# A two-layer fp32 trunk: W1 and conv input products with stationary weights and paired high and low activations

### Which function is being tuned?

```python
def reference(x, c, mod_w, mod_b, ...):
    cond = jax.nn.silu(c)
    for i in range(2):
        mod = (cond @ mod_w[i] + mod_b[i])[:, None, :]          # 2048 -> 6 * 2048
        sh_m, sc_m, g_m, sh_f, sc_f, g_f = jnp.split(mod, 6, axis=-1)
        h = x * (1.0 + sc_m) + sh_m
        y = stick_breaking_attention(h, ...) if i == 0 else short_conv_mixer(h, ...)
        x = layer_norm(alpha * x + (1.0 + g_m) * y, ln_g[i, 0], ln_b[i, 0])
        h = x * (1.0 + sc_f) + sh_f
        y = jnp.square(jax.nn.relu(h @ w1[i] + b1[i])) @ w2[i] + b2[i]   # 2048 -> 8192 -> 2048
        x = layer_norm(alpha * x + (1.0 + g_f) * y, ln_g[i, 1], ln_b[i, 1])
    return x
# short_conv_mixer: (b, c, u) = split(h @ w_in, 3); b * causal_depthwise_conv3(c * u) @ w_out
```

### What was edited?

1. 41 groups (W1 without the first group of each layer, conv input without its first) run with the weights stationary. `h_high` and `h_low` lie side by side in `h_split`; for each weight tile of 128 x 128 one matmul of `w_high` streams 512 columns (256 of high, 256 of low activations), one of `w_low` streams the 256 high columns. The group uses four banks out of six that rotate; ScalarE copies the right half of each bank (with W1's bias), VectorE adds the left half and, for W1, does the squared ReLU. The output has features on the partitions, without transposes.
2. Modulation blocks past the first two are summed by eight transposes and a VectorE reduction, gates as before; there is one accumulator instead of two.
3. The first modulation block is two half blocks (256 columns each of shift and scale), x is loaded and turned first for 512 columns, the rest among the Q and K products, and the first three Q groups take their first chunks ahead of the second half block.
4. Gate rows and rows of b2 are loaded later, during the groups behind a norm.

```diff
+            def feature_group(w, hook=None):
+                for j in range(NCH):
+                    pe.wait_ge(raw_used, w * NCH + CREDIT_RAW + j + 1)
+                    for m in range(GT):
+                        if j == 0:
+                            pe.wait_ge(banks_free, bank_free(w, m))
+                        dst, c = bank[BANKS_OF[w][m]], slice(m * P, (m + 1) * P)
+                        for kk in range(CK):
+                            k = CK * j + kk
+                            pe.matmul(dst[:, :], w_high[:, j % SLOTS, kk, c], h_split[:, k].rearrange("p s t -> p (s t)"),
+                                      start=k == 0, stop=False, skip_group_check=True)
+                            ins = pe.matmul(dst[:, T:2 * T], w_low[:, j % SLOTS, kk, c], h_high[:, k, :],
+                                            start=False, stop=k == KT - 1, skip_group_check=True)
+                        if j == NCH - 1 and m < GT - 1:
+                            ins.then_inc(feat_mult, 1)
...
-                            group(wf + g, g % 2, h_high, h_low, None,
-                                  (lambda: turn(uf + g - 1, (g - 1) % 2, rows_loop)) if g else None)
+                            feature_group(wf + g, (lambda: turn(U_MLP[layer], w0, rows_loop)) if wf + g == w0 + 1 else None)
...
+    ROTATING = [0, 1, 2, 3, 5, 6]
...
+            def empty_low(w):
...
+                for m in range(GT):
...
+                    src = bank[BANKS_OF[w][m]][:, T:2 * T]
...
+                        ins = act.activation(low_part[:, m, :], src, ACT.Identity, scale=1.0, bias=vec[:, at:at + 1])
+                    ins.then_inc(low_out, 1)
...
+            def evict(w, dst):
+                for m in range(GT):
+                    dve.wait_ge(low_out, GT * FEATURED[w] + m + 1)
+                    dve.tensor_tensor(dst[:, m, :], low_part[:, m, :], bank[BANKS_OF[w][m]][:, 0:T], ALU.add
+                                      ).then_inc(banks_free, 1)
+                if not W_CIN <= w < W_COUT:
+                    dve.wait_ge(banks_free, RELEASED[w])
+                    dve.scalar_tensor_tensor(out=feat, in0=feat, scalar=0.0, in1=feat, op0=ALU.max, op1=ALU.mult
+                                             ).then_inc(squared, 1)
...
             def sum_mod(b):
-                pe.wait_ge(mod_comb, b + 1)
+                pe.wait_ge(mod_chain, block_chained(b))
+                acc = mod_acc[:, b % 2, :]
...
+                elif b > 1:
...
+                    for t in range(WT):
+                        dst = turned_sums(b)[t // GT][:, t % GT * P:(t % GT + 1) * P]
+                        ins = pe.transpose(dst, acc[:, t * P:(t + 1) * P], ident[:])
                 else:
-                    for t in range(WT):
-                        ins = pe.matmul(mod_ps[:, t:t + 1], mod_acc[:, 0, t * P:(t + 1) * P], ones[:, 0:1],
+                    for t in range(WT // 2):
+                        ins = pe.matmul(mod_ps[:, t:t + 1], acc[:, t * P:(t + 1) * P], ones[:, 0:1],
                                         start=True, stop=True)
...
-            load_tiles(0, KT)
-            for n in range(N_HEADS + AHEAD):
+            x_rows = x[0].rearrange("(t p) d -> p t d", p=P)
+            load_tiles(0, RING)
+            sp_.dma_start(res[:, :, 0:GC], x_rows[:, :, 0:GC]).then_inc(x_in, 16)
+            load_tiles(RING, PAIRS)
+            load_chunk(0)
+            load_tiles(PAIRS, PAIRS + 2)
+            for n in range(1, FIRST_STEP):
                 load_chunk(n)
+                load_tiles(PAIRS + n + 1, PAIRS + n + 2)
...
             sum_mod(0)
+            for p in range(LEADING):
+                start_rows(p, 0)
+            sum_mod(1)
+            for p in range(LEADING):
+                start_rows(p, 1)
```

More of the change, by code:

```diff
@@ L95, in block_of, with reduced @@
     def block_of(unit, half=HALVES - 1):
-        return QUARTERS + HALVES * UNIT_ORDER.index(unit) + half
+        return STARTS + HALVES * UNIT_ORDER.index(unit) + half
     def is_gate(b):
-        return b >= QUARTERS and unit_of(b)[0] in GATES
+        return b >= STARTS and unit_of(b)[0] in GATES
+    def reduced(b):
+        return sum(not is_gate(i) for i in range(2, b + 1))
     def mods_written(b):
-        return 2 * QUARTERS + sum(not is_gate(i) for i in range(QUARTERS, b + 1))
+        return 2 * STARTS + sum(not is_gate(i) for i in range(STARTS, b + 1))
@@ L104, in build_trunk, with chained, tile_loaded, block_chained @@
+    def chained(i):
+        if i < START_TILES:
+            return i // PAIRS * PART_OPS + 2 * (i % PAIRS + 1)
+        return 2 * PART_OPS + i - START_TILES + 1
+    def tile_loaded(i):
+        return 16 * sum(2 if s < START_TILES else 1 for s in range(i % RING, i + 1, RING))
+    def block_chained(b):
+        return PART_OPS * (b + 1) if b < 2 else chained(KT * b - 1)
     AHEAD = 4
     N_V, N_O, N_HEADS, N_MLP0 = W_V * NCH, W_O * NCH, W_O * NCH + SLOTS, W_MLP[0] * NCH
-    TILES_FIRST = KT + AHEAD
+    LEADING = 3
@@ L120, in tiles_early, with featured, bank_free, norm_banks @@
         return (1, 1, 2)[(n - N_HEADS - 10) % 3] if n < N_HEADS + 22 else 0
+    def featured(w):
+        layer = int(w >= W_MLP[1])
+        if W_CIN <= w < W_COUT:
+            return w > W_CIN
+        return w > W_MLP[layer] and (layer == 1 or w < W_CIN) and (w - W_MLP[layer]) % (2 * NG) < NG
+    ROTATING = [0, 1, 2, 3, 5, 6]
+    BANKS_OF = [[2 * (w % 2), 2 * (w % 2) + 1] for w in range(W_O)]
+    RELEASED = [CREDIT_BANKS + BANK0 + w + 1 for w in range(W_O)]
+    turn_at = 0
+    for w in range(W_O, W_END):
+        width = GT if featured(w) else TT
+        BANKS_OF.append([ROTATING[(turn_at + i) % len(ROTATING)] for i in range(width)])
+        RELEASED.append(RELEASED[-1] + (GT if featured(w) else 1))
+        turn_at += width
+    FEATURED = [sum(featured(v) for v in range(w)) for w in range(W_END)]
+    def bank_free(w, i):
+        v = max((v for v in range(w) if BANKS_OF[w][i] in BANKS_OF[v]), default=W_O - 1)
+        return RELEASED[v - 1] + BANKS_OF[v].index(BANKS_OF[w][i]) + 1 if featured(v) else RELEASED[v]
+    def norm_banks(n):
+        busy = BANKS_OF[W_TAIL[n] + NG - 1] + BANKS_OF[W_TAIL[n] + NG]
+        return [b for b in ROTATING if b not in busy] + [7, 4]
     H_HIGH_ORDER = [(0, 0), (0, 1), (0, 2), (1, 0), (1, 1), (1, 2), (0, 3), (1, 3)]
@@ L135, in build_trunk @@
                          (W_MLP[1] * NCH + 12, W_MLP[1] * NCH + 160, UNITS + GATE_F)):
-        first, last, free = done, (block_of(unit) + 1) * KT, 0
+        first, last, free = done, block_of(unit) * KT, 0
         TILES_OF += [0] * (n0 - len(TILES_OF))
@@ L208, in build_trunk @@
         stats = sb("stats", [P, TT, NG, 6])
+        sums = sb("sums", [P, WT])
         moments = sb("moments", [P, TT, 2])
@@ L216, in build_trunk, with turned_sums, start_ps, x_in_ps @@
         o_ps = [bank[2][:, 0:T], bank[3][:, 0:T]]
-        x_ps = [bank[5], bank[6], bank[7], bank[4]]
-        gate_ps = [bank[6], bank[7]]
+        x_ps = [[bank[b] for b in norm_banks(n)] for n in range(LNS - 1)]
+        gate_ps = [bank[4], bank[7]]
+        def turned_sums(b):
+            return bank[4], bank[1 if b == HEADS_BLOCK else 7]
+        c_ps = bank[5][:, 0:KT]
+        def start_ps(p):
+            return (bank[5], bank[6]) if p == LEADING - 1 else (bank[2 * (p % 2)], bank[2 * (p % 2) + 1])
+        def x_in_ps(b):
+            return bank[b] if b < TT else bank[7]
+        def h0_rows(b):
+            return stage[:, 0, b * GT // 2:(b + 1) * GT // 2] if b < 2 else stage[:, (b - 1) % 2]
         LEAD = 3
         STEPS = HEADS + 3
+        c_in = sem("c_in")
+        c_turned = sem("c_turned")
         small_in = sem("small_in")
@@ L462, in _, with empty_x @@
             act.activation(vec[:, V_CW:V_ALL], bank[6][:, 0:V_ALL - V_CW], ACT.Copy).then_inc(turned_out, 1)
[L463 to L467, removed]
+            def empty_x(b):
+                g, t = divmod(b, TT)
                 act.wait_ge(turned, 5 + b + 1)
                 act.activation(x_t[:, GT * g:GT * (g + 1), toks(t)],
-                               bank[b % 4][:, :].rearrange("p (k t) -> p k t", k=GT), ACT.Copy
+                               x_in_ps(b)[:, :].rearrange("p (k t) -> p k t", k=GT), ACT.Copy
                                ).then_inc(turned_out, 1)
+            for b in range(TT):
+                empty_x(b)
             def load_gate(n):
@@ L481, in load_rows, with load_y, load_later @@
                 act.dma_start(b_dst, ln_b[n // 2, n % 2].partition_broadcast(P)).then_inc(rows_in, 16)
-            def load_y(layer):
-                for t in range(TT):
-                    act.dma_start(y_tok[:, t, :], mlp_b2[layer].partition_broadcast(P)).then_inc(y_in, 16)
+            def load_y(layer, t):
+                act.dma_start(y_tok[:, t, :], mlp_b2[layer].partition_broadcast(P)).then_inc(y_in, 16)
+            def load_later(n, g):
+                if g == 1:
+                    load_gate(n + 1)
```

(104 more changed lines are left out.)

301 lines of the change are left out of this document (182 added, 119 removed).

### Where does the old version spend its time?

How to read it: one execution, slowest core, us unless ns; L and a number is a source line. 1 busy time by engine, 2 the same in 40 slices (tenths; PEclk the granted TensorE clock), 3 DMA queues, 4 the chain that set the end, 5 groups by cost and what they waited for, 6 DMA issues and landing times.

```text
span 2338.3 us, 28116 instructions
## 1 busy us (share of the span) xinstructions
PE 2256.4 (96%) x10981; PEld 1899.6 (81%) x10981; DVE 1677.2 (72%) x1671; ACT 1138.3 (49%) x1424; POOL 25.7 (1%) x55
## 2 busy tenths in 40 slices
PE   3999999999999999999999999999999999999997
PEld 3999877777888888888878888887788888888885
DVE  6888988868777776777877798776765555555556
ACT  2677454365445435435545444436544544543642
POOL 0000011000000000000000000000000000000000
PEclk7999999999999999999999999999999999999998
DMA  9999997778888888887858878876767677666662
GB/s 356 388 367 354 370 328 245 286 258 311 293 286 280 287 291 275 295 288 271 279 178 308 316 282 297 285 237 215 261 226 242 212 238 234 211 187 190 186 228 87
DMA packets 276899, 627.08 MB, mean 268 GB/s; under 512 B 18960, under 2 KB 19488, under 8 KB 274464
## 3 DMA queue, kind: packets, MB, share of 16 engines
q1 hardware_dynamic: 273536, 606.15, 76.0%
q10 hardware_dynamic: 3232, 19.15, 2.0%
HBM read 623.12 MB, written 2.10 MB: 267 GB/s over the span
## 4 chain that ended last, share of the span: by engine, by line
PE 88%; DVE 5%; DMA 3%; ACT 2%; issue 2%; POOL 0%; ACTq 0%; SPq 0%; DVEq 0%
PE bank L1098 25%; PE bank L1099 25%; PE bank L1100 25%; DMA mod_raw<-in_mod_w 3%; PE bank L1088 3%; PE bank L1090 3%; PE bank L1091 3%; PE bank L1108 1%; DVE w_low L770 1%; DVE mod_acc L731 1%; PE bank L1120 1%; PE bank L1117 1%; ACT w_high L491 0%; ACT stage L595 0%; POOL probs L397 0%
## 5 line engine op out<-in xcount | busy, mean ns | idle before, releaser
L491 ACT ACTIVATE w_high<-raw 128x1024 fp32r<-128x1024 f32 x768 | 809.6, 1059 | 1058.2 <-PE bank L1100 1045.4
L770 DVE TENSOR_TENSOR w_low<-raw,w_high 128x1024 fp32r<-128x1024 f32 x768 | 935.7, 1223 | 525.7 <-ACT w_high L491 525.0
L1098 PE MATMUL bank<-w_high,h_high 128*128 128x512 f32 x1664 | 660.1, 397 | 14.7 <-DVE w_low L770 12.1
L1099 PE MATMUL bank<-w_low,h_high 128*128 128x512 f32 x1664 | 651.4, 391 | 0.0
L1100 PE MATMUL bank<-w_high,h_low 128*128 128x512 f32 x1664 | 651.3, 391 | 0.0
L1098 PE MATMUL bank<-w_high,hid_high 128*128 128x512 f32 x1152 | 449.8, 390 | 0.0
L1100 PE MATMUL bank<-w_high,hid_low 128*128 128x512 f32 x1152 | 448.3, 389 | 0.0
L1099 PE MATMUL bank<-w_low,hid_high 128*128 128x512 f32 x1152 | 448.2, 389 | 0.0
L731 DVE SCALAR_TENSOR_TENSOR mod_acc<-mod_raw,cond,mod_acc 128x1024 f32<-128x1024 f32 x336 | 428.6, 1280 | 21.7 <-DMA mod_raw<-in_mod_w 21.1
L1098 PEld LDWEIGHTS bank<-w_high,h_high 128*128 128x128 f32 x1664 | 314.6, 189 | 86.8 <-issue 11.4
L1100 PEld LDWEIGHTS bank<-w_high,h_low 128*128 128x128 f32 x1664 | 314.6, 189 | 66.6
(11 more groups left out here) (110 smaller groups left out, 1008.8 us busy)
## 6 DMA issues: line engine op xcount, KB each, us to landing
raw<-in_mlp_w SPq DMA_DIRECT2D x512, 512.0 KB, 4.4
mod_raw<-in_mod_w SPq DMA_DIRECT2D x384, 512.0 KB, 6.2
raw<-in_attn_w_qkv SPq DMA_DIRECT2D x96, 512.0 KB, 7.0
raw<-in_conv_w_in SPq DMA_DIRECT2D x96, 512.0 KB, 5.2
raw<-in_attn_w_o SPq DMA_DIRECT2D x32, 512.0 KB, 6.0
raw<-in_conv_w_out SPq DMA_DIRECT2D x32, 512.0 KB, 4.9
gate_row<-in_mod_b ACTq DMA_DIRECT2D x4, 1024.0 KB, 7.3
y<-in_mlp_b ACTq DMA_DIRECT2D x4, 1024.0 KB, 16.8
```

The costliest lines, as they stand in the source:

```text
L491: act.activation(w_high[:, n % SLOTS], raw[:, n % NCH], ACT.Copy).then_inc(high_done, 1)
L770: dve.tensor_tensor(w_low[:, n % SLOTS], raw[:, n % NCH], w_high[:, n % SLOTS].bitcast(F32), ALU.subtract).then_inc(raw_used, 1)
L1098: pe.matmul(dst, high[:, k, c], wh, start=k == 0, stop=False, skip_group_check=True)
L1099: pe.matmul(dst, high[:, k, c], wl, start=False, stop=False, skip_group_check=True)
```

### What were the times without the change?

| | before |
|---|---|
| median of 3 runs | 2338.8 us (2338.12 to 2340.74) |
| profiled execution | 2340.1 us, span 2338.3 us |
| TensorE (PE) busy | 2256.4 us, 96% |
| VectorE (DVE) busy | 1677.2 us, 72% |
| ScalarE (ACT) busy | 1138.3 us, 49% |
| DMA | 627.08 MB, mean 268 GB/s |
| chain that ended last | PE 88%, DVE 5%, DMA 3%, ACT 2%, issue 2% |

### Faster or slower?

The kernel needs nearly the same time, 0.42% less.

The changed kernel takes 2329.8 us (median of six runs, 2325.7 to 2331.4) against 2338.5 us of the kernel before; the ratio is 0.9958, 95% interval 0.9943 to 0.9972. It is faster by 8.7 us, not by 40. The profiled execution took 2325.9 us with a span of 2324.1 us.

What follows compares the result with a forecast made beforehand. From about 620 us on TensorE bounds the kernel; matmuls +19, transposes -36, sums -13, start -13 and moved transposes of x +3 sum to about -40 us, so 2298 us, range 2278 to 2320.

Steps and rivals of the forecast that it cites:

- The eviction: In the 41 groups, the third tile waits for ScalarE's copy and VectorE's add; work fits the last chunk, almost no wait.
- the strongest way to the other side: Bank release queued behind splits and modulation sums stalls PE some 2 us at 41 boundaries: +82, 2380 us; slower: 0.10.
- The matmuls of the new form: In each of 41 W1 and conv groups, 22.30 us instead of 21.84 for 32 more instructions: +19 us.
- The transposes: The 41 W1 and conv groups lose their eight transposes, 0.87 us a group: -36 us.
- The start: First product, waiting until 48.23 us while DMA is saturated, could come 15 to 18 us forward; -13 us kept.
- the turned x: Transposes of x moved in among the products at the start cost +3 us.
- The sums: Modulation block sums by eight transposes take 0.87 instead of 1.78 us, over some 14 blocks on the path: -13 us.

### Why was the prediction right in direction and wrong in size?

The forecast was 2298 us, 40 us faster; measured were 8.7 us. The main cause: the new form of the 41 W1 and conv input groups, forecast to gain 17 us, costs 12.5 us. With only that form put back the changed kernel took 2317.3 us against 2329.8, and 2338.5 before. The rest of the change thus gains some 21 us, and the form turned more than half of it away. That these 21 us are near the 23 us that the forecast gave to start, sums and turned x is luck: at the second W1 group of the first layer the kernel with the old form was only 0.5 us ahead of the kernel before (507.98 for 508.48 us), and behind it eight sums gave 7.5 us and two groups beside the row loads, which the forecast had no term for, 10.7 us.

- **The eviction (judged to fit into the last chunk, almost no wait).** This step failed most. VectorE now adds the halves of each bank, 1.4 us a group, and does the squared ReLU, 1.2 us; it is busy 91 us longer than with the old form (1776.6 for 1685.5 us), ScalarE 64 us less. In seven groups VectorE came to the eviction late, behind residual rows, modulation tiles and splits, and PE lost 17.5 us there, the slow pairs behind a wait included. With the scaling of the residual rows cut to one column the three losses behind it (4.8, 5.8 and 0.8 us) went and the kernel took 2316.4 us, 13.4 us less; with the same scalings done earlier in the group it took 2333.8 us, no less than the 2329.8, and VectorE ran without a gap from 519 us to the eviction at 533 us. The forecast had named this as the strongest way to the other side, with 2 us at each of 41 boundaries; it happened at seven, up to 5.8 us at one.
- **The matmuls of the new form (22.30 us a group, +19 us).** The columns are the same, but the steps of 512 and 256 columns do not add up when they alternate: undisturbed groups ran at 22.6 us (most) or at 22.2, on average at 22.48, which makes the term +30 us (41 x 0.72 over a bare old group of 21.76). With the two wide matmuls ahead of the two narrow ones a group took 22.28 us and the kernel 2323.2 us, 6.6 us less. The Trainium skill, "TensorE: Matmul & The Clock Gate", section "Back-to-back issue gap", says that the spacing of matmuls in a stream is set by weight loads and matmuls together. That the pace here goes with the order (22.28 for 22.48 us a group) fits it; no run took the loading of the weights apart from the matmuls.
- **The transposes (-36 us)** were sized well: an old group with them takes 22.65 us, 0.89 above the bare 21.76. But since the new group takes 22.48, the form could gain only 7 us on PE even without a wait.
- **The start (-13 us, and +3 for the turned x).** The first product came 20.4 us earlier (27.80 for 48.23 us), more than the 15 to 18 us thought possible, but the first V product only 4.3 us earlier, and the second W1 group 2.9 us (505.59 for 508.48 us). The forecast laid the late start to bytes alone. Yet before, VectorE's products of the first block began at 14.80 us and then waited 0.4 us at a time at most for bytes; now they begin at 6.73 us, as c is loaded and turned by itself. No run put that back alone. PE went nearly idle for 9.1 us between the two half blocks; later it waited 3.4 us more, for weight splits and a sum whose bytes came late (from 48 to 237 us DMA moved 379 GB/s at a busy share of 1.0), and x was turned in between. With half the bytes of the modulation blocks behind the first half block, V came 7.0 us earlier and the kernel took 2322.2 us; the gap itself shrank by 1.8 us only, so VectorE's chain of sums and the making of h set it more than bytes do. The step that failed was to count on keeping 13 us of the earlier start: VectorE's queue and late bytes took back most of it.
- **The sums (-13 us).** A sum takes 0.9 instead of 1.7 us of PE, as forecast. Between the kernel before and the one with the old form put back, eight sums behind the first W1 group gave 7.5 us; up to that group, sums and start together gave 0.5 us. Sums against ones in the changed kernel gave 2332.6 us, 2.8 us more with overlapping intervals, and PE waited 9.2 instead of 12.5 us for evictions, VectorE having no reductions to do; the share of the sums in the end stays unsettled.
- **Not foreseen: the later row loads.** Before, VectorE stood still 8.5 us at 511 us for a modulation tile while about 5 MB of rows were landing, and PE lost 6.3 us in the group from 508.48 us, and 4.4 us at the same place of the second layer (both counted beyond 22.65 us). With the rest of the change kept and the old form put back, VectorE's stop there is 3.4 us and both groups run in 22.65 us. The two traces show this; no run moved the loads alone. Timeline of VectorE, the kernel before and then the one with the old form put back:

```profile
519.69 1.29 DVE L731 SCALAR_TENSOR_TENSOR mod_acc<-mod_raw,cond,mod_acc 128x1024 f32<-128x1024 f32 x1 [8.54 <-DMA mod_raw<-in_mod_w]
```

```profile
513.91 1.28 DVE L871 SCALAR_TENSOR_TENSOR mod_acc<-mod_raw,cond,mod_acc 128x1024 f32<-128x1024 f32 x1 [3.35 <-DMA mod_raw<-in_mod_w]
```

### What carries over to other kernels?

When a change takes work off the bottleneck by giving another engine the release of its buffers, add up that engine's queue in the fullest group, not on average: 76% busy over the span was full where the residual rows were scaled. Equal streamed columns do not mean equal time; cost a new mixture of widths as a mixture, with a margin, and try its order. An earlier start is worth only as much as the engines and the data behind it can keep up with.

### What did the runs show of the hardware?

The same sequence of alternating 512- and 256-column matmuls with a weight load each ran in two steady paces, 347 and 353 ns a pair (22.2 and 22.6 us a group), even over the eight chunks of an undisturbed group; with both wide ones ahead of both narrow ones it ran at 348 ns. What picks the pace is open. After a wait of 4.1 us a pair took 0.64 instead of 0.35 us; the windows of the changed kernel show the granted clock there, ahead of DMA share and GB/s:

```profile
1261.00:1265.00 4.00, 0.00 (x0) 0.00 (x0) 4.00 (x6) 0.00 (x0) 0.00 (x0) 0.97 0.93 356
1265.00:1268.00 3.00, 2.95 (x9) 2.56 (x10) 3.00 (x5) 0.00 (x0) 0.00 (x0) 0.50 0.94 354
1268.00:1272.00 4.00, 4.00 (x23) 3.44 (x23) 2.60 (x3) 2.00 (x2) 0.00 (x0) 0.97 0.86 273
```

It is 0.50 of full speed behind the wait, so 1.2 of 2.4 GHz, and back within some 3 us: the two longest waits, 2.9 and 4.1 us, cost 4.8 and 5.8 us.
